# Six double pieces of projections in place of twelve between the steps of an RWKV-7 recurrence

**Profiler page.** The page is one execution under the profiler, slowest core; times in us unless marked ns, Lnnn a source line. Parts: engine busy times, 40 slices in busy tenths (PEclk is TensorE's granted clock), DMA queues, the critical chain, the costliest instruction groups (busy, mean ns, idle before and its releaser), DMA issues. The chain is left out here.

```text
span 1671.6 us, 38316 instructions; the slowest of 8 cores (1663.3 to 1671.6 us)
## 1 busy us (share of the span) xinstructions
PE 1464.9 (88%) x15674; PEld 1337.0 (80%) x15674; DVE 1240.9 (74%) x2270; ACT 762.1 (46%) x1653; POOL 599.6 (36%) x740
## 2 busy tenths in 40 slices
PE   4687647999999999999999999999999999865958
PEld 3677536899898989889898989889898989764736
DVE  1799844677888888888888888887888887873172
ACT  3222245545555554554555555454555554321141
POOL 1465513534343434434343434434343433301030
PEclk9887666799999999999999999999999999995669
DMA  6311414100000001010000000010000101207411
GB/s 139 101 63 46 139 66 120 52 27 27 27 26 27 27 27 35 27 44 27 27 27 27 27 27 27 27 52 27 27 27 27 39 33 43 83 27 248 144 64 51
DMA packets 55838, 88.80 MB, mean 53 GB/s; under 512 B 29776, under 2 KB 32848, under 8 KB 53616
## 3 DMA queue, kind: packets, MB, share of 16 engines
q1 hardware_dynamic: 55664, 86.35, 16.3%
HBM read 72.69 MB, written 13.65 MB: 52 GB/s over the span
## 5 line engine op out<-in xcount | busy, mean ns | idle before, releaser
L1323 PE MATMUL b_pj<-b_x_hi,b_w_hi 128*128 128x256 f32 x1152 | 341.8, 297 | 32.7 <-DVE b_w_lo L1093 31.7
L1323 PE MATMUL b_pj<-b_x_lo,b_w_hi 128*128 128x256 f32 x1152 | 341.2, 296 | 0.0
L1323 PE MATMUL b_pj<-b_x_hi,b_w_lo 128*128 128x256 f32 x1152 | 340.7, 296 | 0.0
L1323 PEld LDWEIGHTS b_pj<-b_x_hi,b_w_hi 128*128 128x128 f32 x1152 | 222.9, 194 | 41.4 <-issue 26.7
L851 ACT ACTIVATE b_keep<-b_raw,b_mu 128x256 f32<-128x256 f32 x144 | 73.3, 509 | 361.7 <-DVE b_raw L1118 360.4
L1016 POOL COPY b_carry<-b_raw 128x1 f32<-128x1 f32 x144 | 40.1, 278 | 542.0 <-ACT b_raw L852 541.7
L1323 PEld LDWEIGHTS b_pj<-b_x_hi,b_w_lo 128*128 128x128 f32 x1152 | 223.2, 194 | 6.4
L1323 PEld LDWEIGHTS b_pj<-b_x_lo,b_w_hi 128*128 128x128 f32 x1152 | 222.9, 193 | 6.4
L1356 PE MATMUL b_bank<-b_U,b_L_T 128*64 128x64 f32 x2560 | 184.0, 225 | 11.6 <-DVE b_U L1222 9.6
L1356 PEld LDWEIGHTS b_bank<-b_U,b_L_T 128*64 128x64 f32 x2560 | 161.9, 138 | 33.6 <-DVE b_U L1222 13.3
L1230 DVE STREAM_TRANSPOSE b_U_T<-b_U 64x512 f32<-64x512 f32 x256 | 180.7, 706 | 6.0
(11 more groups left out here) (203 smaller groups left out, 3150.8 us busy)
## 6 DMA issues: line engine op xcount, KB each, us to landing
b_xT<-in_xT_seen SPq DMA_DIRECT2D x16, 1024.0 KB, 4.9
b_xT<-in_x_seen SPq DMA_DIRECT2D x16, 1024.0 KB, 4.8
a_w<-in_w_units SPq DMA_DIRECT2D x20, 512.0 KB, 3.3
out_w<-in_w_out SPq DMA_DIRECT2D x8, 512.0 KB, 14.6
b_mix<-in_w_prefix SPq DMA_DIRECT2D x5, 576.0 KB, 9.9
a_xT<-in_xT_own SPq DMA_DIRECT2D x4, 544.0 KB, 9.8
a_x<-in_x_own SPq DMA_DIRECT2D x1, 2048.0 KB, 14.9
own_mix<-a_mix SPq DMA_DIRECT2D x8, 256.0 KB, 2.6
```

Source lines behind the costliest of these rows:

```text
L1323: last = pe.matmul(pj[g % 2][:], w[:, kb, cs], x[:, m % 2, kb], start=kb == 0 and n == 0, stop=kb == KB - 1 and n == 2)
```

**Timings so far.**

- median of 3 runs: 1675.17 us (1671.85 to 1675.97)
- profiled execution: span 1671.6 us, slowest of 8 cores (1663.3 to 1671.6 us)
- TensorE matmul busy: 1464.9 us (88%)
- VectorE busy: 1240.9 us (74%)
- ScalarE busy: 762.1 us (46%)
- GpSimd busy: 599.6 us (36%)
- projections of the state stage (L1323), matmul busy: 341.8 + 341.2 + 340.7 us
- granted TensorE clock, mean of the slowest core: 0.919

**Task.**

```python
h = rmsnorm(x, pre_g[l])
p = h @ w_in[l]
ps = token_shift(p[..., :N_SHIFT], mu_shift[l])
r, k, v, z_r = (ps[..., i * D_RWKV:(i + 1) * D_RWKV] for i in range(4))
...
def step(state, inp):
    r_t, w_t, k_t, v_t, kk_t, a_t = inp
    sa = jnp.einsum('bhvk,bhk->bhv', state, -kk_t)
    state = (state * w_t[:, :, None, :]
             + sa[..., None] * (kk_t * a_t)[:, :, None, :]
             + v_t[..., None] * k_t[:, :, None, :])
    y = jnp.einsum('bhvk,bhk->bhv', state, r_t)
    return state, y
```

**Patch.** The same projection matmuls stand at six points (0, 2, 4, 6, 8, 10) with twice the share, and none at the points 1, 3, 5, 7, 9 and 11. In an even slot that is 20 matmuls at each of six points in place of 10 at each of twelve, in an odd slot 16 in place of 8. The points at which VectorE, ScalarE and GpSimd take a unit follow from the same shares.

```diff
-FILL_SHARES = (10, 10, 10, 10, 10, 10, 10, 10, 10, 10, 10, 10)
+FILL_SHARES = (20, 0, 20, 0, 20, 0, 20, 0, 20, 0, 20, 0)
 FILLS = len(FILL_SHARES)
```

**Effect.** The kernel now needs 5.9% more time.

The kernel with six double pieces takes 1779.04 us (median; 1774.32 to 1800.14) beside 1675.97 us for the kernel before in the same comparison: a ratio of 1.059 (95% interval 1.052 to 1.065), slower by 5.9%. The ratios here are taken over the fast runs alone (the 1800.14 us was a slow one), so they differ a little from the quotient of the medians, which is 1.062 here. The profiled execution has a span of 1777.2 us. Nothing was added to the work: both kernels have 38316 instructions.

A forecast was written before the change was run, and what follows sets the result against it. TensorE, with no slack in the steady state stage, was to bound the kernel. New waits of 2.7 us less passages and old waits gave about +0.7 us a slot, over 30 slots +21 us: 1696 us, between 1668 and 1716.

The forecast's parts named there:

- six passages: TensorE, each slot: six switches into and out of a piece go, 0.2 us each, saving 1.2 us, perhaps 1.5.
- The 0.75 us ahead of the first state step: Odd slots: TensorE's 0.75 us wait for VectorE goes, since eight more matmuls then stand before that step.
- The uncovered Q: TensorE waits for VectorE's Q where no piece stands between: 0.6 us with only value transposes behind, 1.0 at the last level.
- The wait of 0.4 us ahead of the second y step: TensorE, the y step behind the first state update: a new wait of some 0.4 us.
- The delay where a unit ends with its piece: One level of each slot: VectorE's scaling of the unit delays the transpose and then Q, 0.5 to 0.7 us.
- the estimate was 2.7: All new waits of TensorE in a slot together: 2.7 us.
- the 0.1 to 0.5 us of the forecast: Old TensorE waits that go, averaged over odd and even slots: 0.1 to 0.5 us a slot.
- the 0.7 us a slot: Net added time in each of 30 slots with projections beside a recurrence: about +0.7 us, allowing for the larger passage saving.
- the largest saving of passages: TensorE, each slot: upper end of what the six removed passages save, perhaps 1.5 us in place of 1.2.

**Why the prediction was wrong: the direction held, the size did not.**

Forecast was 1696 us, slower by about 1.2% through uncovered waits for Q; measured were 1779 us, slower by 5.9%, or 103 us. A slot is one of the 32 rounds of the state stage, a piece is a run of projection matmuls between two steps of the recurrence on TensorE, and Q is the matrix that VectorE masks out of such a step's result before the next step can use it.

**The main cause** is that two things changed at once and made each other worse. (1) The points at which VectorE, ScalarE and GpSimd take a finished unit come from the same shares, so they moved with the pieces, and GpSimd's instructions came to lie over VectorE's on the path. With the double pieces kept on TensorE and only these points put back, the kernel took 1719 us, which leaves 46 of the 103 us: 57 us are theirs. (2) No piece covers VectorE's masking of Q at the levels 16 and 32 of the doubling. With these two double pieces split again as well, it took 1682 us, another 37 us less, and 9 us above the kernel before. Counted the other way round the shares differ: with the two pieces split and the points left where they had moved, it took 1755 us, only 21 us less: undone singly the two give 57 and 21 us, together 94. (These differences go by the medians, each against the kernel before of its own comparison.)

**The step that failed** is the one that took the other engines' work as it stood. The prediction used the moved points only for VectorE's scaling of a unit and never asked what GpSimd does behind them. A unit is 24 matmuls, and the points are the 12 places in a slot. In even slots the third unit now falls to point 6 in place of 7, GpSimd mixes it ahead of its 4.6 us subtraction x_lo (the low part of the next input block), and x_lo starts later, over the state update. That update took 3.81 us in place of 0.69 (1.03 in the kernel before, where it met only the end of x_lo), so VectorE came late to U, the matrix behind it, and the TensorE step of level 16 that reads U (q16) waited 1.71 us. With x_lo put ahead of that unit, and nothing else changed, the update took 0.69 us, the even slot 39.4 us in place of 41.4, and the kernel 1754 us.

The same happens at the end of odd slots. VectorE's timeline there, and GpSimd's, in the kernel with the double pieces:

```profile
881.57 0.58 DVE L157 SCALAR_TENSOR_TENSOR b_ss<-b_ss 128x2 f32<-128x2 f32 x1
882.18 0.69 DVE L1253 TENSOR_TENSOR b_A<-b_k,b_W 64x512 f32<-64x512 f32 x1
882.90 1.31 DVE L1130 TENSOR_SCALAR b_diag<-shape_consts_state,b_ss 128x128 f32<-128x128 f32 x2
```

```profile
881.50 0.64 POOL L1017 TENSOR_TENSOR b_mix<-b_raw,b_keep 128x255 f32<-128x255 f32 x1
882.10 0.19 POOL L1018 TENSOR_TENSOR b_mix<-b_carry,b_keep 128x1 f32<-128x1 f32 x1
883.09 1.04 POOL L1041 TENSOR_TENSOR b_k<-b_mix,b_vec 128x512 f32<-128x512 f32 x1 [0.81 <-POOL b_mix L1018]
```

The same instructions in an odd slot of the kernel before:

```profile
905.75 0.14 DVE L157 SCALAR_TENSOR_TENSOR b_ss<-b_ss 128x2 f32<-128x2 f32 x1
905.93 0.69 DVE L1253 TENSOR_TENSOR b_A<-b_k,b_W 64x512 f32<-64x512 f32 x1
906.65 0.48 DVE L1130 TENSOR_SCALAR b_diag<-shape_consts_state,b_ss 128x128 f32<-128x128 f32 x2
```

The pair of diagonal matrices took 1.31 us (0.48 in the kernel before) and ended at 884.21, just behind GpSimd's 884.13; the small step ahead of it took 0.58 us (0.14). That is 0.83 + 0.44 = 1.27 us, what the wait of step rs (the scale of the norms, made from these matrices) grew by, from 0.61 to 1.87 us. With the old points it was 0.61 again. The last unit had moved from point 11 to 10, and so did what GpSimd does behind it.

The Trainium skill, page "SBUF — State Buffer", section "Who interferes with whom", states that a VectorE instruction with two SBUF inputs contends with a GpSimd instruction that reads SBUF, and that whichever issues first has the shared ports for its whole length while the other blocks. The state update, which ended 0.56 us after x_lo, agrees with that: x_lo had begun 1.33 us before it. Its neighbour with one input in PSUM, under the same x_lo, kept its 0.69 us. That the two smaller instructions at the end of the odd slot were held in the same way is read from the overlap alone; the run with the old points shows only that the delay comes and goes with the point of the last unit.

**A second step was missing: the clock.** The prediction held it at full speed. In the kernel before, the granted clock is 1.00 in the steady slots. With double pieces 6 of 14 even slots have a stretch at about half of full speed, the lower of the two levels (1.2 in place of 2.4 GHz). The windows of the kernel after, from the end of an odd slot (columns: stretch, length, busy us of TensorE, weight load, VectorE, ScalarE, GpSimd, granted clock, DMA share, GB/s):

```profile
876.00:884.20 8.20, 5.02 (x80) 4.57 (x80) 7.20 (x18) 1.91 (x5) 1.96 (x4) 0.94 0.00 0
884.20:890.70 6.50, 6.44 (x37) 5.87 (x38) 1.89 (x5) 2.88 (x10) 0.62 (x1) 0.55 0.01 3
890.70:894.00 3.30, 3.30 (x35) 3.23 (x36) 3.07 (x6) 2.14 (x4) 0.00 (x0) 1.00 0.00 0
```

TensorE was busy 5.0 of 8.2 us, with waits of 0.96, 0.94 and 1.87 us close together, and then the clock was low for some 6 us: the first two steps of the next slot (L1415 and L1424) took 5.2 us together in place of 3.1. About 12 us of the loss are such stretches, by the slots' lengths. Once the points are back and the two pieces split, there are none, so they come with the waits. Why one slot has a stretch and another with the same waits has none is not settled; no run here separates it.

**Held, step by step:** removing six passages of 0.2 us into and out of a piece was to save 1.2 us a slot; the projections' stretches became 0.99 us shorter in an even slot and 1.28 in an odd one, waits taken out. The 0.75 us ahead of the first state step in odd slots went, as forecast. The uncovered Q was put at 0.6 us at level 16 and 1.0 at the last; measured 0.94 and 0.94 (with the old points level 16 was 0.35 in even and 1.21 in odd slots). The wait of 0.4 us ahead of the second y step was 0.34 and 0.17. The delay where a unit ends with its piece, 0.5 to 0.7 us, was 0.71 in odd slots at level 4. Leaving out the two collisions, the waits of the kernel with double pieces come to 2.4 us in an even and 3.4 us in an odd slot (beside the 0.61 of step rs that was there before); the estimate was 2.7.

**A saving was over-sized.** The slot keeps only part of what the passages save. Steps of the recurrence that now follow each other directly give some of it back: outside the pieces, with the waits taken out, the steps take 0.65 us longer in an even and 0.6 to 0.7 in an odd slot than in the kernel before (21.17 to 21.82 us in an even one). What is left of the forecast 1.2 us is 0.3 to 0.4 in an even slot and 0.6 in an odd one. On the other side more old waits went than the 0.1 to 0.5 us of the forecast: odd slots had 1.6 us of them beside step rs (0.75, 0.25, 0.39 and 0.22), even ones none that the profile lists, which is 0.8 on average.

**The terms as added** do not give the 0.7 us a slot either: 2.7 less 1.2 less 0.1 to 0.5 is 1.0 to 1.4, and 0.7 takes the largest saving of passages (1.5) and the largest of old waits together. The kernel that keeps the double pieces and takes the units at the old points shows the sum without the collisions: 1.4 us in an even slot and 0.7 in an odd one, 1.05 on average, or 32 us, and 13 us more at half the clock. Its waits grew by 1.6 us a slot on average, where the forecast's terms have 2.2 to 2.6, and 0.5 us came off for the passages. So the two errors lean against each other, and that this sum lies near the forecast one is partly luck. The forecast of 1696 falls 23 us short even of that kernel.

**What to carry to other kernels.**

Before moving pieces of work in one engine's order, list everything that is placed by the same numbers, and follow each of the other engines to its next long instruction: here a unit taken one point earlier let a 4.6 us instruction of GpSimd start 4 us later in its slot, over a VectorE instruction on the path that it holds up. A piece that hides another engine's latency is worth the wait it hides (0.9 us here) and costs at most a passage of some 0.2 us, so merge only where a step stands in between that covers as much. And where two causes feed the same wait, undo them together as well as singly: splitting two pieces again won 37 us with the other cause gone, and 21 us with it in place.

**What the runs showed of the hardware that I had not expected.**

- A VectorE tensor_tensor with both inputs in SBUF, 0.69 us alone, is recorded as 3.81 us when it starts 1.3 us into a GpSimd instruction of 4.58 us; the wait is in its duration and in no idle time, so it shows as busy time: this line alone has 36 of the 48 us that VectorE is busy longer (84.8 in place of 48.7 us). A tensor_tensor with one input in PSUM was not touched.
- A scalar_tensor_tensor on 128x2 elements went from 0.14 to 0.58 us, and a tensor_scalar on 128x128 from 0.28 to 1.11 us, while GpSimd's instructions of 0.64 and 1.04 us ran beside them.
- TensorE's granted clock fell to half behind waits of 0.94 to 1.87 us close together, though it was busy 5.0 of 8.2 us there, and with the two pieces split behind a wait of 2.86 us; by the slots' lengths a stretch cost 0.9 to 2.2 us of an even slot.
